# Delta rule's block inversion: products with 64 moving columns in place of 128

## The edit

The products of levels 1 to 6 keep the operand that is loaded as weights, and take as moving operand only the left (or, for R's update, the right) columns of each pair of blocks: 64 columns per head, which lie side by side in the PSUM bank. ScalarE copies 256 elements per partition into the left columns of X, and VectorE subtracts 256 elements from the left columns of T or the right columns of R. X is still loaded whole as weights for R's update, so its other columns are set to zero: once in the set-up, for level 1, and after each level by a memset of 256 elements in front of R's update.

```diff
--- before.py
+++ after.py
@@ -611,6 +611,19 @@
         X_BANK, Y_BANK = (6, 4), (7, 5)
         col = lambda x: slice(x * P, (x + 1) * P)
 
+        def of_one(ap, lv, right):
+
+            return ap.rearrange("p (n h r) -> p n h r", h=2, r=1 << lv)[:, :, right, :]
+
+        def of_four(ap, lv, right):
+
+            return ap.rearrange("p x (n h r) -> p (x n) h r", h=2, r=1 << lv)[:, :, right, :]
+
+        def halves(m, lv, updates, x=None):
+
+            a, n = (256 * updates, 256) if x is None else (256 * updates + 64 * x, 64)
+            return ps[m][:, a:a + n].rearrange("p (n r) -> p n r", r=1 << lv)
+
         def second_pe(E, products, products_and_sums, parts_ready, one_tile, part_of_tile, rows_tile, turn, h_hi, h_lo):
             pe = E.eng
             y_hi, y_lo = (lambda k: B["yH"][:, k, :]), (lambda k: B["yL"][:, k, :])
@@ -790,8 +803,10 @@
                         E.wait("gd_T")
                         E.at("gd_R", 14 * tb + 2 * (lv - 1) + c + 1)
                     for x in range(4):
-                        out = ps[X_BANK[c]][:, col(x)]
-                        mm = pe.matmul(out, g["N"][:, x], g["T"][:, x], start=True, stop=True) if lv else turn(out, g["N"][:, x])
+                        if lv:
+                            mm = pe.matmul(halves(X_BANK[c], lv, 0, x), g["N"][:, x], of_one(g["T"][:, x], lv, 0), start=True, stop=True)
+                        else:
+                            mm = turn(ps[X_BANK[c]][:, col(x)], g["N"][:, x])
                     mm.then_inc(sems("gd_X"), 1)
 
                 def updates(lv, c):
@@ -800,10 +815,10 @@
                     E.wait("gd_Xc")
                     if lv < LEVELS - 1:
                         for x in range(4):
-                            mm = pe.matmul(ps[Y_BANK[c]][:, col(x)], g["R"][:, x], g["X"][:, x], start=True, stop=True)
+                            mm = pe.matmul(halves(Y_BANK[c], lv, 0, x), g["R"][:, x], of_one(g["X"][:, x], lv, 0), start=True, stop=True)
                         mm.then_inc(sems("gd_Y"), 1)
                     for x in range(4):
-                        mm = pe.matmul(ps[X_BANK[c]][:, col(x)], g["X"][:, x], g["R"][:, x], start=True, stop=True)
+                        mm = pe.matmul(halves(X_BANK[c], lv, 1, x), g["X"][:, x], of_one(g["R"][:, x], lv, 1), start=True, stop=True)
                     mm.then_inc(sems("gd_YT"), 1)
 
                 off_blocks(0, 0)
@@ -1029,7 +1044,7 @@
                 for lv in range(1, LEVELS):
                     for c in range(2):
                         E.eng.wait_ge(sems("gd_X"), 14 * tb + 2 * lv + c + 1)
-                        act.activation(G[c]["X"], bank4(X_BANK[c]), ACT.Copy).then_inc(sems("gd_Xc"), 1)
+                        act.activation(of_four(G[c]["X"], lv, 0), halves(X_BANK[c], lv, 0), ACT.Copy).then_inc(sems("gd_Xc"), 1)
                 for c in range(2):
                     E.wait("gd_v")
                     act.activation(G[c]["X"], bank4(2 + c), ACT.Copy).then_inc(sems("gd_vc"), 1)
@@ -1283,6 +1298,7 @@
                         decay_blocks(tb, 1)
                     E.wait("gd_kk")
                     chain(v.tensor_tensor(g["aT"], bank4(3), g["X"], ALU.mult))
+                    v.memset(of_four(g["X"], 1, 1), 0.0)
                     v.tensor_tensor(g["LT"], g["LT"], bank4(2), ALU.mult)
                     v.tensor_tensor(g["aT"], g["aT"], wide(C("upi")), ALU.mult).then_inc(sems("gd_setup"), 1)
                     E.wait("gd_setup")
@@ -1302,9 +1318,14 @@
                         g = G[c]
                         if lv < LEVELS - 1:
                             E.wait("gd_Y")
-                            v.tensor_tensor(g["T"], g["T"], bank4(Y_BANK[c]), ALU.subtract).then_inc(sems("gd_T"), 1)
+                            T = of_four(g["T"], lv, 0)
+                            v.tensor_tensor(T, T, halves(Y_BANK[c], lv, 0), ALU.subtract).then_inc(sems("gd_T"), 1)
                         E.wait("gd_YT")
-                        v.tensor_tensor(g["R"], g["R"], bank4(X_BANK[c]), ALU.subtract).then_inc(sems("gd_R"), 1)
+                        if lv < LEVELS - 1:
+                            pairs = g["X"].rearrange("p x (n g h r) -> p (x n) g h r", g=2, h=2, r=1 << lv)
+                            v.memset(pairs[:, :, 1, 0, :], 0.0)
+                        R = of_four(g["R"], lv, 1)
+                        v.tensor_tensor(R, R, halves(X_BANK[c], lv, 1), ALU.subtract).then_inc(sems("gd_R"), 1)
                 for c in range(2):
                     g = G[c]
                     E.wait("gd_kS")
```

## The computation

```python
L = jnp.where(strict, jnp.einsum('bhnid,bhnjd->bhnij', k_beta, kc) * decay, 0.0)
T = lax.linalg.triangular_solve(eye + L, jnp.broadcast_to(eye, L.shape),
                                left_side=True, lower=True, unit_diagonal=True)
v_corr = jnp.einsum('bhnij,bhnjd->bhnid', T, v_beta)
k_cumdecay = jnp.einsum('bhnij,bhnjd->bhnid', T, k_beta * jnp.exp(gc)[..., None])
def step(state, inp):
    q_i, k_i, v_i, kcd_i, g_i, a_i = inp
    v_new = v_i - jnp.einsum('bhcd,bhde->bhce', kcd_i, state)
    o = (jnp.einsum('bhcd,bhde->bhce', q_i * jnp.exp(g_i)[..., None], state)
         + jnp.einsum('bhij,bhje->bhie', a_i, v_new))
    g_last = g_i[..., -1]
    k_w = k_i * jnp.exp(g_last[..., None] - g_i)[..., None]
    state = state * jnp.exp(g_last)[..., None, None] + jnp.einsum('bhcd,bhce->bhde', k_w, v_new)
    return state, o
```

## The kernel as it stood

| what | value |
|---|---|
| median of 3 runs | 3324.44 us (3320.74 to 3330.17) |
| profiled execution, time / span | 3330.52 us / 3328.3 us |
| TensorE busy | 3246.3 us, 98% of the span |
| VectorE / ScalarE / GpSimd busy | 2233.0 / 750.4 / 1834.9 us |
| mean granted TensorE clock | 0.994 of full speed |
| line 794, passes busy in the levels | 52.5 us, x384 |
| line 806 | 50.3 us, x384 |
| line 803 | 43.0 us, x320 |
| lines 1305 / 1307 / 1032 | 27.5 / 33.0 / 28.7 us |

### Its profile

The page is one execution under the profiler, slowest core; times in us unless marked ns, Lnnn a source line. Parts: engine busy times, 40 slices in busy tenths (PEclk is TensorE's granted clock), DMA queues, the critical chain, the costliest instruction groups (busy, mean ns, idle before and its releaser), DMA issues.

```text
span 3328.3 us, 40572 instructions
## 1 busy us (share of the span) xinstructions
PE 3246.3 (98%) x15897; PEld 2702.2 (81%) x15897; DVE 2233.0 (67%) x3356; ACT 750.4 (23%) x1208; POOL 1834.9 (55%) x994
## 2 busy tenths in 40 slices
PE   6999999999999999999999999999999999999999
PEld 5787778887877887888888888888878887888887
DVE  6966389963436258776755888788854336888884
ACT  2142322211124121222121111155531001111110
POOL 4637367766541553011665666633356666777675
PEclk9989999999999999999999999999999999999999
DMA  3213123332321221000333444355553336556652
GB/s 133 83 58 100 52 89 99 98 95 89 108 76 32 88 83 58 14 17 29 120 103 116 141 138 139 133 196 210 205 178 108 124 122 200 188 194 197 202 193 98
DMA packets 164524, 391.67 MB, mean 118 GB/s; under 512 B 10864, under 2 KB 69488, under 8 KB 162288
## 3 DMA queue, kind: packets, MB, share of 16 engines
q1 hardware_dynamic: 73408, 262.70, 24.0%
q10 hardware_dynamic: 90928, 126.39, 11.2%
HBM read 326.14 MB, written 62.91 MB: 117 GB/s over the span
## 4 chain that ended last, share of the span: by engine, by line
PE 84%; DVE 11%; issue 2%; ACT 1%; DMA 1%; POOL 0%; DVEq 0%; ACTq 0%; POOLq 0%
PE banks L1517 22%; PE banks L1518 22%; PE banks L1519 22%; PE banks L907 3%; DVE sb_sq L2224 3%; PE banks L378 2%; PE banks L794 1%; PE banks L806 1%; DVE sb_tmp L2234 1%; PE banks L803 1%; PE banks L1553 1%; DVE sb_sq L2222 1%; PE banks L1555 1%; PE banks L1554 1%; DVE sb_zL L546 1%
## 5 line engine op out<-in xcount | busy, mean ns | idle before, releaser
L1505 POOL TENSOR_TENSOR sb_wL<-sb_raw,sb_wH 128x1024 fp32r<-128x1024 f32 x495 | 1206.7, 2438 | 1466.6 <-PE banks L1519 1404.1
L1517 PE MATMUL banks<-sb_hH,sb_wH 128*128 128x512 f32 x2040 | 820.6, 402 | 12.3 <-ACT sb_sq L1119 3.1
L1518 PE MATMUL banks<-sb_hL,sb_wH 128*128 128x512 f32 x2040 | 797.7, 391 | 0.0
L1519 PE MATMUL banks<-sb_hH,sb_wL 128*128 128x512 f32 x2040 | 797.5, 391 | 0.0
L1500 POOL TENSOR_SCALAR sb_wH<-sb_raw 128x1024 fp32r<-128x1024 f32 x495 | 644.6, 1302 | 15.0 <-DMA sb_raw<-in_weights 15.0
L1517 PEld LDWEIGHTS banks<-sb_hH,sb_wH 128*128 128x128 f32 x2040 | 385.3, 189 | 96.5 <-issue 12.3
L1519 PEld LDWEIGHTS banks<-sb_hH,sb_wL 128*128 128x128 f32 x2040 | 384.4, 188 | 81.5
L1518 PEld LDWEIGHTS banks<-sb_hL,sb_wH 128*128 128x128 f32 x2040 | 385.4, 189 | 73.6 <-issue 1.7
L1517 PE MATMUL banks<-sb_pzH,sb_wH 128*128 128x512 f32 x1024 | 399.6, 390 | 7.6 <-DVE sb_xT L1469 5.5
L1518 PE MATMUL banks<-sb_pzL,sb_wH 128*128 128x512 f32 x1024 | 399.1, 390 | 0.0
L1519 PE MATMUL banks<-sb_pzH,sb_wL 128*128 128x512 f32 x1024 | 398.8, 389 | 0.0
(11 more groups left out here) (434 smaller groups left out, 4687.6 us busy)
## 6 DMA issues: line engine op xcount, KB each, us to landing
sb_raw<-in_weights SPq DMA_DIRECT2D x495, 512.0 KB, 3.3
gates<-sb_stage ACTq DMA_DIRECT2D x16, 2048.0 KB, 7.8
acts<-sb_sq ACTq DMA_DIRECT2D x96, 256.0 KB, 2.0
sb_Gt<-gates ACTq DMA_DIRECT2D x24, 1024.0 KB, 7.3
sb_Ga<-acts ACTq DMA_DIRECT2D x24, 1024.0 KB, 11.2
sb_Gt<-gates ACTq DMA_DIRECT2D x4, 2048.0 KB, 10.5
sb_xT<-in_xT SPq DMA_DIRECT2D x4, 512.0 KB, 9.9
acts<-sb_xT ACTq DMA_DIRECT2D x1, 2048.0 KB, 7.8
```

The source lines that it names most:

```text
L1505: nc.gpsimd.tensor_tensor(wL[:, t % LOS, :], raw[:, t % RAWS, :], wH[:, t % HIS, :].bitcast(F32), ALU.subtract).then_inc(sems("weights_lo" ...
L1517: pe.matmul(out, hi, H, start=start, stop=False)
L1518: pe.matmul(out, hi, L, start=False, stop=False)
L1519: return pe.matmul(out, lo, H, start=False, stop=stop)
```

## On the chip

Run time went up by 3.3%.

The change made the kernel slower: 3433.01 us, the median of 4 runs (3432.13 to 3435.43), against 3323.2 us of before (4 runs, 3320.74 to 3330.17), a ratio of 1.0328 (95% interval 1.031 to 1.0346). That is 110 us, far outside the predicted range. The profiled execution took 3435.43 us, with a span of 3433.2 us against 3328.3.

A forecast was written before the change was run, and what follows sets the result against it. The prediction took weight loads, about 0.111 us per pass, to pace the levels; under 1 us from R's update and 1.5 to 2 from ScalarE, against about 2 us of memsets, gave 3323 us, between 3314 and 3332.

The forecast's parts named there:

- the sum: Whole kernel: small gains at R's update and ScalarE's copy against added set-up memsets, about zero, 1 us less.
- weight loads set the pace: Levels of block inversion: loading weights, not moving columns, paces the 1088 passes, leaving them near 0.111 us each.
- one-column sums: Norm's column sums, eight passes moving one column each: weights load in 0.97 us, as in eight passes of a level.
- The wait for R's update: Each level, 0.22 us waiting: shorter subtraction but added memset, 0.66 against 0.69 us; under 1 us gained over 20 levels.
- ScalarE's waits at level 1: Only level 1 waits for ScalarE's copy, 5.9 us; the copy falls by about a third, some 1.5 to 2 us back.
- The set-up's memsets: Set-up, where VectorE's chain is the path: eight added memsets of 0.23 us cost about 2 us more.

## Looking back

### Why the prediction was wrong

**The main cause.** With 64 moving columns in every product, TensorE's granted clock falls to half while level 1 runs, and the narrow passes of levels 2 to 6 do not bring it back: 0.50 of full speed, the lower of the two levels (1.2 instead of 2.4 GHz), though TensorE is shown busy for 40.00 of 40.00 us. A level then takes 10.24 us instead of 5.57. From the start of level 2 to the first product behind the levels it is 47.79 us per block instead of 26.14 (chain of waits, alike in all four blocks), 21.65 more, and 4 x 21.65 = 87 us of the 112.5 us by which the whole delta rule grew (254.0 to 366.5 us, from the first block's set-up to the first operation behind the last block); the rest, some 26 us, lies in level 1, the set-up and the first products behind the levels. The clock came back among those products behind the levels, which move 128 columns.

That it is the width, and above all the width of level 1, the runs showed by putting it back. With all products at 128 columns, and everything else of the change kept, the kernel took 3331.65 us, 1.0034 times before (1.0021 to 1.0046), and the clock was 1.00 through the levels but for a dip where the fourth block's begin. With level 1 alone at 128 columns it took 3331.54 us in one run, beside 3330.61 us of before, and the narrow levels 2 to 5 ran at a clock of 1.00.

**Where the sum failed.** The prediction said that weight loads set the pace, 0.111 us per pass, and that 64 columns would leave the 1088 passes there. The first half is right: at full clock eight narrow passes load in 0.97 us, just as eight wide ones and eight one-column sums do. The step that failed is to take 0.111 us for a constant. It holds for one clock, and the prediction carried the clock of before, 1.00 in the levels, over to a kernel whose products move half as many columns. At the lower level the loads are 0.214 us apart. 1088 passes x 0.103 us would be 112 us if all fell, close to the 112.5 by which the delta rule grew (longer waits are in that too); the prediction could have written this down as its rival for the slower side, and had none.

The one-column sums that it measured the load by were a burst of eight beside wide passes, at full clock. They answer what a load takes at that clock, and could not answer whether the clock stays up under tens of microseconds of narrow passes. Yet the trace of before held rows at the other level too. Early in the kernel, two bursts of sixteen such loads, with six passes of 512 columns between them, and a window of before:

```profile
230.27 1.87 PEld L378 LDWEIGHTS banks<-sb_consts,sb_sq 128*128 128x128 f32 x16 [0.56 <-issue]
...
234.18 3.74 PEld L378 LDWEIGHTS banks<-sb_consts,sb_sq 128*128 128x128 f32 x16
...
234.00:252.00 18.00, 18.00 (x67) 16.26 (x67) 3.48 (x14) 1.68 (x5) 3.35 (x2) 0.50 0.10 30
```

The second burst takes 3.74 us instead of 1.87, at a granted clock of 0.50 with TensorE shown busy for 18.00 of 18.00 us. The profiled execution of the change kept 1.00 in the same work, so this fall does not come in every execution. From these rows the lower level could have been priced beforehand.

**What the clock did, in more detail.** In these runs the level depended on the one before. With wide passes added only where the levels begin, 176 of them, the narrow levels 3 to 6 kept 1.00 and the kernel took 3352.11 us, 81 us less than the change with more work to do. With one wide pass after every group instead, the first block entered its levels at 1.00 and kept it, while three blocks fell where their levels begin and stayed at 0.50 to the end of them; 3453.67 us. With only the first products, or only the updates narrow, the clock fell where the second to fourth blocks begin and came back within their levels, 3343.92 and 3342.15 us.

The Trainium skill, "TensorE: Matmul & The Clock Gate", section "What's actually happening", says that the throttled state is the default and that activity releases it. The traces show the two levels, 0.50 and 1.00; which of them is the default no run here shows. What the traces add is that busy as the profile counts it does not settle the level: with 40.00 of 40.00 us shown busy the clock stayed at 0.50 in the change, and with 20.00 of 20.00 us of the same narrow passes it stayed at 1.00 where it had entered so.

**The small terms.** The wait for R's update in each level was to stay, since a memset of 0.23 us would eat what the subtraction gained. The memset is 128 elements and 0.165 us, not 256 and 0.23, the subtraction behind it 0.371 instead of the 0.43 assumed, together 0.54 instead of 0.69. With all products wide again, at full clock, the sixteen first passes take 1.81 us instead of 2.00, so 0.19 us per level came back, about 20 x 0.19 = 4 us instead of under 1; in the change itself the lower clock hid it (3.41 us). ScalarE's waits at level 1 fell from 5.9 to 4.3 us, 1.6 us, as forecast.

The set-up's memsets were forecast at about 2 us and cost more. Before, TensorE waited 0.31 us for VectorE ahead of level 1 in the second to fourth block; in the change it waited 2.66 us. Each half's memset of 0.27 us moves VectorE's chain against GpSimd. VectorE's product with the mask that picks a level's blocks, and GpSimd's subtraction for a weight tile, second block, before and in the change:

```profile
1375.48 0.69 DVE L1267 TENSOR_TENSOR sb_tmp<-sb_gd,sb_consts 128x512 f32<-128x512 f32 x1
1375.63 2.76 POOL L1505 TENSOR_TENSOR sb_wL<-sb_raw,sb_wH 128x1024 fp32r<-128x1024 f32 x1 [5.64 <-PE banks L1519]
...
1393.46 2.87 DVE L1282 TENSOR_TENSOR sb_tmp<-sb_gd,sb_consts 128x512 f32<-128x512 f32 x1
1393.44 2.34 POOL L1526 TENSOR_TENSOR sb_wL<-sb_raw,sb_wH 128x1024 fp32r<-128x1024 f32 x1 [6.86 <-PE banks L1540]
```

Before, VectorE started first and its product took 0.69 us; in the change GpSimd started first and the product, which TensorE waits for, took 2.87. (Before, a later VectorE operation met the subtraction instead, 2.24 us, and left TensorE a wait of 0.24 us.) The first half's mask met another such subtraction in the same way, 2.86 us at 1382.82, and TensorE's wait ahead of the tile of the z projection that follows rose from about 0.33 to 1.12 us. The Trainium skill, "SBUF — State Buffer", section "SBUF: two separate sides", says that a VectorE operation with two operands in SBUF and a GpSimd instruction that reads SBUF share a port pair, which the first to start holds for its whole instruction. The trace agrees: 2.34 + 0.69 us is near the 2.87 seen. With these memsets moved behind the masks of level 1, the first wait was 0.28 us, the kernel took 3422.11 us in one run, 11 us less than the change, and the delta rule 353.6 us instead of 366.5. The two waits alone are (2.66 - 0.31) + (1.12 - 0.33) = 3.1 us in each of three blocks. So this term was some 9 to 13 us rather than 2, but it is not what made the kernel slower by 110: the clock fell in that run too.

**What stays open.** What it is about the narrow products that lets the clock fall is not shown, only that their width decides it here. Why the kernel with all products wide is still 10 us over before by the medians was taken apart only in part. In its profiled execution (3325.16 us, the shortest of ten) the delta rule takes 258.2 us against 254.0: the longer waits, some 9 us, and a dip of the clock where the fourth block's levels begin (0.79 in a window of 8 us) against the 4 us from the shorter update and 1.6 from ScalarE. Its slower executions show a lower mean clock (0.991 at 3340.69 us, 0.996 at 3325.16) and have no trace. Whether the short waits inside level 1 are needed for the fall, or narrow products after the set-up would do it without any wait, was not tried.

### What to carry to other kernels

A pass whose pace is set by its weight load gained nothing here from fewer moving columns, and lost the clock: price such a change at both levels of the granted clock, and read the clock of the stretch first when a trace comes back slower with the same number of passes. Wide work that leads into a narrow stretch can save it: here making one level of six wide again gave back about 100 of 110 us. And a short operation added to one engine's queue can cost more than its own length when it changes which operation meets another engine's work.

### What the runs showed that was not expected

The same narrow passes ran at either level for tens of microseconds, depending on the level at which they began: 0.50 for 40 us in the change, 1.00 for 20 us with wide passes before them. Ahead of the delta rule, in work that the change leaves alone, some 20 us of column sums and 512-column passes ran at 0.50 in the profiled execution of before and at 1.00 in that of the change. Adding 176 passes, some 40 us of TensorE work, made the changed kernel 81 us faster. And a VectorE product of 128x512 elements that usually takes 0.69 us took 2.87 us while GpSimd worked on a weight tile.
